# Two-layer transformer with a 32-expert mixture: blocks of 96 and 64 slots in order of load, and another row order for W1 and W3

**Trace summary.** How to read it: one execution, slowest core, us unless ns; L and a number is a source line. 1 busy time by engine, 2 the same in 40 slices (tenths; PEclk the granted TensorE clock), 3 DMA queues, 4 the chain that set the end, 5 groups by cost and what they waited for, 6 DMA issues and landing times.

```text
span 2487.9 us, 42249 instructions
## 1 busy us (share of the span) xinstructions
PE 2159.3 (87%) x16831; PEld 1229.1 (49%) x16831; DVE 666.0 (27%) x1665; ACT 478.8 (19%) x1127; POOL 378.8 (15%) x505
## 2 busy tenths in 40 slices
PE   3888889688958999999993799999968999999991
PEld 3676665465434444444442567767543444444440
DVE  2333444443661100011004511211561110001105
ACT  1222222343001111111113422322201111111111
POOL 0000004100002222222211110010002222222211
PEclk8998999899978999999996899999978999999996
DMA  9643343202044999999995111230445999999983
GB/s 285 198 161 128 119 136 126 82 0 101 26 161 170 382 387 389 385 385 375 392 354 166 37 34 29 55 103 4 177 161 203 380 377 386 383 381 380 371 309 104
DMA packets 273256, 546.32 MB, mean 220 GB/s; under 512 B 28980, under 2 KB 67948, under 8 KB 271776
## 3 DMA queue, kind: packets, MB, share of 16 engines
q1 hardware_dynamic: 250080, 494.29, 55.0%
q0 software_dynamic: 17232, 26.94, 3.3%
q10 hardware_dynamic: 5872, 24.07, 2.8%
HBM read 541.92 MB, written 36.43 MB: 232 GB/s over the span
## 4 chain that ended last, share of the span: by engine, by line
PE 80%; DMA 7%; DVE 6%; issue 3%; ACT 3%; SPq 1%; POOL 1%; ACTq 0%; POOLq 0%; DVEq 0%; PEld 0%; PEldq 0%
PE PB L756 18%; PE PB L764 9%; PE PB L777 9%; PE PB L694 6%; PE PB L781 5%; PE PB L597 4%; PE PB L563 4%; DMA ROWS<-in_w_mod 4%; PE PB L655 3%; PE PB L505 3%; PE PB L581 3%; PE PB L644 2%; PE PB L647 2%; PE PB L458 2%; PE PB L521 2%
## 5 line engine op out<-in xcount | busy, mean ns | idle before, releaser
L756 PE MATMUL PB<-BIG,HT 128*64 128x512 f32 x2048 | 457.0, 599 | 0.0
L756 PEld LDWEIGHTS PB<-BIG,HT 128*64 128x64 f32 x2048 | 142.1, 138 | 270.0 <-issue 270.0
L777 PE MATMUL PB<-BIG,HT 128*64 128x512 f32 x1024 | 233.8, 598 | 1.1 <-ACT HT L1103 1.1
L764 PE MATMUL PB<-BIG,HT 128*32 128x256 f32 x4096 | 234.3, 380 | 0.0
L764 PEld LDWEIGHTS PB<-BIG,HT 128*32 128x32 f32 x4096 | 126.5, 110 | 89.0 <-issue 12.1
L505 PE MATMUL PB<-BIG,HT 128*128 128x256 f32 (+1 forms) x576 | 156.4, 426 | 9.4 <-issue 5.8
L597 PE MATMUL PB<-BIG 128*128 128x128 f32 x1184 | 159.8, 282 | 4.9 <-ACT BIG L1041 4.9
L597 PEld LDWEIGHTS PB<-BIG 128*128 128x128 f32 x1184 | 145.9, 195 | 13.8 <-ACT BIG L1041 8.1
L1684 DVE TENSOR_TENSOR HT<-HT,PB 128x256 f32<-128x256 f32 x64 | 27.0, 421 | 452.5 <-ACT HT L1097 452.5
L1280 POOL DMA_INDIRECT HT<-h_rows,IX x128 | 132.7, 1037 | 77.4 <-POOL IX L1277 53.0
L1289 POOL DMA_INDIRECT expert_rows<-OO,IY x128 | 129.0, 1008 | 74.5 <-POOL IY L1286 52.4
(11 more groups left out here) (214 smaller groups left out, 2384.2 us busy)
## 6 DMA issues: line engine op xcount, KB each, us to landing
BIG<-in_w SPq DMA_DIRECT2D x192, 2048.0 KB, 14.6
ROWS<-in_w_mod SPq DMA_DIRECT2D x20, 2048.0 KB, 8.4
BIG<-in_w_in_odd SPq DMA_DIRECT2D x24, 512.0 KB, 6.2
OO<-expert_rows ACTq DMA_DIRECT2D x10, 1024.0 KB, 4.9
BIG<-in_w_mod SPq DMA_DIRECT2D x4, 2048.0 KB, 18.3
BIG<-in_w_in_even SPq DMA_DIRECT2D x12, 512.0 KB, 6.4
ROWS<-mod_rows SPq DMA_DIRECT2D x12, 512.0 KB, 7.3
h_rows<-OO ACTq DMA_DIRECT2D x10, 512.0 KB, 2.7
```

The source lines that it names most:

```text
L756: last = mm(PB[CA * h:CA * (h + 1), 2 * u, :], XTA[u][:, at:at + CA], W13[u][:, :, k, 256 * h:256 * (h + 1)], start=k == 0, stop=k == KT - 1)
L764: last = mm(PB[CB * q:CB * (q + 1), 2 * u + 1, 0:256], XTB[u][:, at:at + CB], W13[u][:, :, k, P * q:P * (q + 1)], start=k == 0, stop=k == ...
L777: mm(PB[CA * h:CA * (h + 1), 6, :], HTA[u][:, at:at + CA], W2[u][:, f, 512 * h:512 * (h + 1)], start=f == 0, stop=f == 3)
```

**Old kernel.**

- median of 3 runs: 2480.11 us (2477.6 to 2487.79)
- profiled execution, its own time: 2489.64 us
- its span: 2487.9 us
- TensorE busy: 2159.3 us (87%)
- VectorE, ScalarE, GpSimd busy: 27%, 19%, 15%
- moved by DMA: 546.32 MB, mean 220 GB/s
- granted TensorE clock, mean: 0.936
- in the expert stage, 1000 to 1100 us: TensorE busy 100.00 of 100 us, clock 1.00, 384 GB/s
- in the expert stage, 2000 to 2100 us: TensorE busy 100.00 of 100 us, clock 1.00, 384 GB/s

**Computes.**

```python
def hier_moe(h, router_g, router_e, w1, w3, w2):
    ...                          # group by argmax, top 2 of its 8 experts, gates
    for each expert e, its tokens tok_b:      # w1, w3: 1024 x 512, w2: 512 x 1024
        xb = h[tok_b]
        y = (silu(xb @ w1[e]) * (xb @ w3[e])) @ w2[e]
    ...                          # add y * gate to the token's row
```

**Modification.**

1. The chip counts the tokens of every expert and sorts the experts by that count (experts 0 and 1 stay in front, as their weights are loaded before the counts are known). Places 0, 1 and the even ones are wide blocks (96 slots, 17 of them), the odd ones from 3 on are narrow (64 slots, 15 of them). The 17 fullest experts get the wide places. A narrow block has no B half: no `up_b`, no B part of `down`, no B transposes, gather, scatter or copies. Tokens over 64 there go to the overflow blocks.
2. SyncE reads the expert number of each place from a table in SBUF before it issues the loads, from the third expert on, and the first such read waits for the routing.
3. W1 and W3 (and the router weights) are laid out with rows 8p to 8p+7 of a matrix on partition p, where it was rows p, 128+p, 256+p and so on. The normed rows are stored with their columns in the matching order; the VectorE operation that writes them now reads in steps of 8 elements.
4. Routing has more VectorE operations: counts, a comparison of all pairs of experts (32 x 32), the places, and the inverse table.

The diff, cut to its core:

```diff
-                w1 = A["w1"][l].rearrange("e (k p) f -> e p k f", p=P)
-                w3 = A["w3"][l].rearrange("e (k p) f -> e p k f", p=P)
+                w1 = A["w1"][l].rearrange("e (p k) f -> e p k f", p=P)
+                w3 = A["w3"][l].rearrange("e (p k) f -> e p k f", p=P)
                 w2 = A["w2"][l].rearrange("e (k p) f -> e p k f", p=P)
...
+                def expert_of(e):
+                    return sp.value_load(OVI[0:1, l, ds(e, 1)], min_val=0, max_val=NE - 1)
...
+                wait(sp, "routed", l, 1)
+                load_up(2, 0, expert_of(2))
                 with sp.Fori(1, NE // 2 - 1) as i:
                     for u in (1, 0):
                         e = i * 2 + (1 if u else 2)
-                        load_up(e, u)
-                        load_down(e - 1, 1 - u)
+                        load_up(e, u, expert_of(e))
+                        load_down(e - 1, 1 - u, expert_of(e - 1))
...
-                with pe.Fori(0, NE // 2 - 1) as i:
-                    for u in (1, 0):
-                        e = i * 2 + (1 if u else 2)
-                        ...
-                        main_x(e + 1, 1 - u)
-                        main_up_a(e, u)
-                        main_h(e - 1, 1 - u, e + 2)
-                        up_b(u, "up_free")
-                        main_down(e - 1, 1 - u)
+                with pe.Fori(1, NE // 2 - 1) as i:
+                    e, h = i * 2 + 1, i + 1
+                    taken(e, None)
+                    main_x(e + 1, 0, True)
+                    main_up(e, 1, False)
+                    taken(e + 1, h + 1)
+                    main_h(e - 1, 0, h)
+                    main_down(e - 1, 0, h)
+
+                    taken(e + 1, h + 1)
+                    main_x(e + 2, 1, False)
+                    main_up(e + 1, 0, True)
+                    taken(e + 2, None)
+                    main_h(e, 1, None)
+                    up_b(0, "up_free")
+                    main_down(e, 1, None)
...
-                        st.then(v.tensor_tensor(OO[:, t, :], X[:, t, :], ROWS[:, ROW_SC + m, :], ALU.mult))
-                        v.tensor_tensor(OO[:, t, :], OO[:, t, :], ROWS[:, ROW_SH + m, :], ALU.add).then_inc(S("h2"), 1)
+                        st.then(v.tensor_tensor(TMP, X[:, t, :], ROWS[:, ROW_SC + m, :], ALU.mult))
+                        v.tensor_tensor(by_k(OO[:, t, :], True), by_k(TMP, False), by_k(ROWS[:, ROW_SH + m, :], False), ALU.add
+                                        ).then_inc(S("h2"), 1)
...
+                st.then(v.tensor_reduce(COUNT, PB[:, 6, 256:256 + NE * T].rearrange("p (t e) -> p e t", e=NE), AX.X, ALU.add))
+                st.then(v.scalar_tensor_tensor(out=KEY, in0=COUNT, scalar=float(NE), in1=iota, op0=ALU.mult, op1=ALU.subtract))
+                st.then(v.tensor_scalar(KEY[:, 0:FIXED], iota[:, 0:FIXED], -1.0, float(2 * NE * NTOK), ALU.mult, ALU.add))
+                st.then(v.tensor_tensor(CMP, across(KEY), along(KEY), ALU.is_gt))
+                st.then(v.tensor_reduce(KEY, CMP, AX.X, ALU.add))
+                st.then(v.tensor_scalar(BEFORE[:, 0, :], KEY, NH - 0.5, float(CB), ALU.is_ge, ALU.mult))
+                st.then(v.tensor_scalar(PLACE, KEY, 2.0, -2.0, ALU.mult, ALU.add))
+                st.then(v.tensor_tensor(PLACE, PLACE, KEY, ALU.max))
+                st.then(v.scalar_tensor_tensor(out=PLACE, in0=BEFORE[:, 0, :], scalar=-(NE - 3.0) / CB, in1=PLACE, op0=ALU.mult, op1=ALU.add))
...
+                one = CMP[0:1, :, :]
+                st.then(v.tensor_tensor(one, across(PLACE[0:1, :], 1), along(iota[0:1, :], 1), ALU.is_equal))
+                st.then(v.tensor_tensor(one, one, across(iota[0:1, :], 1), ALU.mult))
+                st.then(v.tensor_reduce(COUNT[0:1, :], one, AX.X, ALU.add))
+                st.then(v.tensor_copy(OVI[0:1, l, 0:NE], COUNT[0:1, :]))
+                v.tensor_copy(OVI[0:1, l, NB:NB + 1], END[0:1, NE - 1:NE]).then_inc(S("routed"), 1)
```

More of the change, by code:

```diff
@@ L28 @@
 MUL = (1 << 16) // CAP + 1
-assert all((r * MUL) >> 16 == r // CAP for r in range(NTOK))
-NOV = (2 * NTOK - 1) // CAP
+assert all((r * MUL) >> 16 == r // CAP for r in range(NTOK + CB))
+NOV = 2 * NTOK // CAP
 NB = NE + NOV
+FIXED = 2
+NH = NE // 2 + 1
 EMPTY = 1 << 20
@@ L214, in build, with is_wide, rows_done @@
         ROW_G, ROW_SC, ROW_SH, ROW_LG, ROW_LB = 0, 2, 4, 6, 7
-        LAYER0 = dict(cT=12, cTa=12, cTd=12, chosen=1, down_free=NE + 2, down_loaded0=8 * NE, down_loaded1=8 * NE, gexp=1, gmax=1,
[L218 to L222, removed]
+        def is_wide(e):
+            return e < FIXED or e % 2 == 0
+        def rows_done(e, u):
+            return 16 * e + 32 if u == 0 else 8 * e + 24
+        ROWS_ALL = [rows_done(NE - 2, 0), rows_done(NE - 1, 1)]
+        LAYER0 = dict(cT=12, cTa=12, cTd=12, chosen=1, down_free=NE + 2, down_loaded0=8 * NE, down_loaded1=8 * NE, gexp=1, gmax=1,
+                      h2_stored=16 * NT, h2=NT, hTa=NT, slot_rows=2, table=1, y_scaled=NT, lnf_moved=NT, lnf_done=NT, hxA=NE, hxB=NH, hxT=NE, hxTa=NE, hxTd=NH, ix=NE, iy=NE, tokens=1, lg_out=NT, lg=NT, mix_used=NT, mix=NT, ranks=1,
+                      routed=1, rowsf=64, rows=128, rw_loaded=32, sgA=NE, sgB=NH, texp=1, top2=1,
+                      up1=NH, up_free=NE + 2, up_loaded0=16 * NE, up_loaded1=16 * NE, wo_loaded=32, xTa=NE, xTd=NH,
+                      xT=NT, x_new=NT, xgT=NE, xg0=ROWS_ALL[0], xg1=ROWS_ALL[1], y_all=1, y_a=NE, y_d=NH, y_stored0=ROWS_ALL[0],
+                      y_stored1=ROWS_ALL[1], yg_used=NT, yg0=8 * NT, yg1=8 * NT, ln_ms=NT, ln_root=NT, lnf_ms=NT, lnf_root=NT)
         CREDIT = dict(y_a=1, y_d=1)
@@ L283, in s @@
             def s(self, what):
-                return S(f"att_{what}" if what in UNIT_STEPS else f"{self.name}_{what}")
+                return S(f"att_{what}" if what in UNIT_STEPS else f"{self.family}_{what}")
             def wait(self, eng, what, n):
-                eng.wait_ge(self.s(what), n + (self.before[what] if what in UNIT_STEPS else 0))
+                eng.wait_ge(self.s(what), n + (self.before[what] if what in UNIT_STEPS else self.first))
             def after(self, other):
@@ L386, in experts @@
                         e = i * 2 + (1 if u else 2)
-                        load_up(e, u)
-                        load_down(e - 1, 1 - u)
-                load_up(NE - 1, 1)
-                load_down(NE - 2, 0)
-                load_down(NE - 1, 1)
+                        load_up(e, u, expert_of(e))
+                        load_down(e - 1, 1 - u, expert_of(e - 1))
+                last = expert_of(NE - 1)
+                load_up(NE - 1, 1, last)
+                load_down(NE - 2, 0, expert_of(NE - 2))
+                load_down(NE - 1, 1, last)
                 def block_weights(b, q):
-                    ex = sp.value_load(OVI[0:1, l, ds(b, 1)], min_val=0, max_val=NE - 1)
+                    ex = sp.value_load(OVI[0:1, l, ds(b + NE, 1)], min_val=0, max_val=NE - 1)
                     sp.wait_ge(S("over_free"), q + 1 + l)
@@ L744, in experts, with x_t @@
             def experts(l):
-                def x_t(u, done):
+                def x_t(u, done, wide):
                     for j in range(4):
-                        tr(PB[:, 4, P * j:P * (j + 1)], XGA[u][:, P * j:P * (j + 1)], ident)
-                    for j in range(2):
+                        last = tr(PB[:, 4, P * j:P * (j + 1)], XGA[u][:, P * j:P * (j + 1)], ident)
+                    for j in range(2 if wide else 0):
                         last = tr(PB[:, 5, P * j:P * (j + 1)], XGB[u][:, P * j:P * (j + 1)], ident)
@@ L766, in up_b, with h_t, down @@
                     last.then_inc(S(done), 1)
-                def h_t(u, done):
+                def h_t(u, done, wide):
                     for j in range(2):
-                        tr(PB[:, 4, P * j:P * (j + 1)], HXA[u][:, P * j:P * (j + 1)], ident)
-                    tr(PB[:, 5, 0:P], HXB[u], ident).then_inc(S(done), 1)
-                def down(u, done):
+                        last = tr(PB[:, 4, P * j:P * (j + 1)], HXA[u][:, P * j:P * (j + 1)], ident)
+                    if wide:
+                        last = tr(PB[:, 5, 0:P], HXB[u], ident)
+                    last.then_inc(S(done), 1)
+                def down(u, done, wide):
                     for f in range(4):
@@ L776, in down @@
                             at = P * (f % 2) + CA * (f // 2)
-                            mm(PB[CA * h:CA * (h + 1), 6, :], HTA[u][:, at:at + CA], W2[u][:, f, 512 * h:512 * (h + 1)],
-                               start=f == 0, stop=f == 3)
-                    for f in range(4):
+                            last = mm(PB[CA * h:CA * (h + 1), 6, :], HTA[u][:, at:at + CA], W2[u][:, f, 512 * h:512 * (h + 1)],
+                                      start=f == 0, stop=f == 3)
+                    for f in range(4 if wide else 0):
                         for q in range(4):
@@ L799, in main_down, with main_x, taken, main_up @@
-                def main_down(e, u):
```

(169 more changed lines are left out.)

66 lines of the change are left out of this document (23 added, 43 removed).

**Effect.** Faster: a run takes 3.3% less time than it did.

| | before | after |
|---|---|---|
| median | 2480.93 us (2477.6 to 2487.79, 4 runs) | 2396.49 us (2392.84 to 2412.16, 4 runs) |
| ratio | | 0.9668, 95% interval 0.9647 to 0.9689 |
| profiled execution, its span | 2487.9 us | 2410.4 us |
| TensorE busy | 2159.3 us | 1991.1 us |
| moved by DMA | 546.32 MB in 273256 packets | 546.29 MB in 155690 packets |

The kernel is 84.4 us faster by the medians and 77.5 us faster by the two profiled spans. The same megabytes move, in 57% of the packets.

A forecast was written before the change was run, and what follows sets the result against it. DMA was to bound the expert stages: 54 us less per layer, less about 4.5 us of routing, net 50 us per layer, about 98 in all, giving 2384 us. It predicted 2386 us, 8 times in 10 between 2345 and 2435.

The forecast's parts named there:

- TensorE was the limit before, and would not be after: Expert stages: TensorE never idle at 17.34 us an expert; a wide and narrow pair falls from 34.7 to 28.9 us, DMA limits.
- DMA was nearly as full before: Expert stages before the change: two experts moved 13.42 MB in 34.6 us at 388 GB/s, 17.2 us each.
- DMA would run at 410 GB/s with the larger packets, 16.1 us an expert: Expert stages: W1 and W3 packets grow from 2 KB to up to 16 KB; 6.6 MB an expert at an estimated 410 GB/s.
- Only some 6 us would follow the last weights: End of each expert stage: after 483 us of weight loads, some 6 us for the last narrow down product.
- Routing would cost 4.5 us a layer: Routing: some twelve more VectorE operations ahead of the tables, about 4.5 us per layer.
- The term that was counted: Routing, VectorE operations ahead of the tables: two of 1024 elements take 2.6 us and the small ones 2 us.
- The inverse table (which place holds which expert) hides behind TensorE: Routing: the inverse table hides behind TensorE, so it was left out of the 4.5 us per layer.
- No overflow block would run: Expert stages: the net gain of 50 us per layer, about 98 in all, holds if no block overflows.
- The way to slower, a lower clock on a TensorE that waits: Expert stages: waiting TensorE is granted clock 0.8, a pair takes 36 us, kernel about 2530 us; slower had chance 0.04.
- Near 2440 us if the larger packets brought nothing: Whole kernel: if the larger packets of W1 and W3 bring nothing, it ends near 2440 us.
- some 50 each had been forecast: Each layer: 54 us less in the expert stretch, about 4.5 us more in routing, net 50 us.

**Why the prediction was right, and where its terms were off.**

The main cause of the measured 84 us is that narrow blocks take TensorE off the path in the steady part of each expert stage, and that the new layout of W1 and W3, with its larger packets, raises the rate of the weights, which then is the limit. Neither part does it alone: with the new row order alone the kernel took 2481.7 us (nothing gained), with the sorted narrow blocks alone 2452.9 us (27 us gained), with both 2396.5 us. The 57 us between the last two (56 of them in the two expert stages) come with 392 GB/s becoming 419.

- **TensorE was the limit before, and would not be after.** Right. Before, it was busy 100 of 100 us; after, 92 of 100. The prediction said that the 5.8 us a narrow expert saves on TensorE would not be gained in full, since the weights would then hold it. So it was: with another 4.6 us of matmuls a pair left out of the changed kernel, it gained only 11 us in all, and a pair still took 31.7 us.
- **DMA was nearly as full before.** Right: with the narrow blocks alone, where the weights set the pace, a pair took 34.2 us; before, where TensorE set it, 34.7. The figure named for it, 17.2 us an expert, is no measure of it: 13.42 MB at 388 GB/s are 17.3 us, which is TensorE's own pace over again.
- **DMA would run at 410 GB/s with the larger packets, 16.1 us an expert.** Right in kind, a little low: 419 GB/s, 15.9 us an expert in the steady part. The 410 was chosen between the 399 GB/s of one stretch and its higher slices, so that it came this near owes something to luck. With only two neighbouring rows of W1 and W3 at a time on a partition, packets of 4 KB at most, it was 407 GB/s and the kernel took 2417.2 us; with rows of 2 KB for W1 and W3 it was 392 GB/s.
- **Only some 6 us would follow the last weights.** This was mis-sized. After W1 and W3 of the last expert land at 1269.3 us, its up product, the previous down product, its own down product and the waits between them take until 1288.1 us: 18.8 us. W2 of the last expert is issued at 1268.6 us, because its buffer is only then free, and lands while the up product runs, so it hides. The stretch from the third expert's load (790.5 us) to the end was 497.6 us, against 489 forecast and 543 before: the tail is 12.8 us longer than forecast, the weights came 4.2 us sooner (478.8 us to the landing at 1269.3 us, against 483). In layer 1 18.8 us follow the last landing too, but the weights came 11.3 us sooner (471.7 us, from 1867.8 to 2339.5 us), so the stretch took 490.5 us: near the forecast 489 because two misses cancel.
- **Routing would cost 4.5 us a layer.** Too low: 5.4 us in layer 0 and 9.2 us in layer 1. The term that was counted was sized well: the new VectorE operations ahead of the tables lengthened the path by 4.1 and 4.0 us, and the two comparisons of 32 x 32 took 1.24 and 1.23 us. Not counted were the last add of the normed rows, which went from 1225 to 2018 ns as its reads now step over 8 elements; the landing of a gather just before the first up product, 2.7 or 2.8 us where it was 2.1, for a cause that no run here shows; and in layer 1 the inverse table, below, and a gap of 3.03 us ahead of GpSimd's first gather where it was 0.90. Before, then after:

```profile
1871.80 1.12 POOL L1280 DMA_INDIRECT HT<-h_rows,IX  x1 [0.90 <-POOL IX L1277]
1845.48 1.11 POOL L1324 DMA_INDIRECT HT<-h_rows,IX  x1 [3.03 <-issue]
```

  That gap is in layer 1 of every kernel run here that has narrow blocks, and in none without; the profile shows nothing that it waits for, and its cause stays open.
- **The inverse table (which place holds which expert) hides behind TensorE.** Only in layer 0, where the chain runs through the tables' matmuls up to 765.4 us. In layer 1, with 16 pairs of those matmuls for 24, the last ends at 1838.1 us and VectorE is still in the inverse table, about 1.7 us longer, as the timeline of the changed kernel shows:

```profile
1837.72 0.41 PE L758 MATMUL PB<-HT 128*128 128x48 f32 x1
...
1838.31 1.21 DVE L1738 TENSOR_REDUCE OO<-OO 1x32 f32<-1x1024 f32 x1
1839.55 0.17 DVE L1739 CAST OVI<-OO 1x32 int32<-1x32 f32 x1
...
1839.83 0.18 DVE L1744 TENSOR_SCALAR OO<-PB 128x48 f32<-128x48 f32 x1
```
- **No overflow block would run.** Right: 1024 up matmuls in each layer, 32 for each of 32 experts.
- **The way to slower, a lower clock on a TensorE that waits.** It did not matter: the granted clock was 0.99 to 1.00 in the steady part. With the old row order and narrow blocks it fell to 0.95, with less TensorE work to 0.93, so the effect exists, but there the weights set the pace and hid it.
- **Near 2440 us if the larger packets brought nothing.** The kernel with narrow blocks and the old row order is that case, and took 2452.9 us.

Together: 94.4 us gained in the experts, 14.6 lost in routing, which leaves 79.8 us; less 5.5 us lost ahead of routing in that run, plus 3.2 us gained between and after these stages (the last block is narrow and has no second down product, which took 1.91 us in each layer before): 77.5 us, the difference of the profiled spans. Net of routing the layers gained 38.9 and 40.9 us, where some 50 each had been forecast. The medians differ by 84.4 us, where 94 had been forecast, from 2480.1 to 2386 us. The forecast's own sum is a little loose: twice 49.5 us is 99 and not 98, and gives 2381 us, not 2384 or 2386.

**What to carry to other kernels.**

When two resources are nearly level (here TensorE at 17.3 us an expert and the transfers at 17.1, as the narrow blocks alone show), relieving one moves the limit by a per cent or so; look for the pair of changes that relieves both, and forecast the result from the second one's best rate. A cheap way to relieve a queue that streams weights is to let each partition read neighbouring rows: the order of a contraction is free to choose as long as both operands follow it. Here the other operand's new order cost one slower add in the path, 0.8 us a layer. Count separately what comes after the last load lands, since it shrinks only with the work, not with the rate.

**What the runs showed of the hardware.**

A packet of the weights' queue cost 103.7 ns at 2439 bytes, 159.2 ns at 3972 and 297.7 ns at 7731: by a line through these three means, an estimate, a fixed part of some 13 to 15 ns beside 27 to 28 bytes a ns, enough to separate 392 from 419 GB/s although no packet of the weights is under 2 KB. The number of separate places in memory that a partition reads for one matrix (8, 4 and 1) changed together with the size, and no run separates the two. The Trainium skill, "DMA: Bandwidth & Descriptors", section "Why small descriptors are slow (HBM only)", names a fixed overhead per packet of about 3 cycles, which would be 3.5 ns, an estimate, if they are cycles of that page's 850 MHz fabric. The trace agrees that there is a fixed part, and has it larger. The same page, "Where 436 GB/s comes from", has about 358 GB/s per core as what binds transfers between HBM and SBUF, 435 as the ceiling of the fabric, and 425 as measured with transfers of 16 MB. One core alone on this chip held 419 GB/s, so 358 did not bind here, and the measurement lies near the other two.

A VectorE add of 128 x 1024 float32 took 1225 ns with neighbouring elements and 2018 ns when it read both operands in steps of 8 elements (32 bytes) and wrote in order. With both reads in steps of 2 elements (8 bytes), in the kernel that has two neighbouring rows of W1 and W3 at a time on a partition, it took 1225 ns again. The lines of the changed kernel and of that one (shortest, median, longest ns):

```profile
L1625 DVE TENSOR_TENSOR OO<-BIG,ROWS x10: 1993/2018/2027, 636.0 to 1802.8; 128x1024 f32<-128x1024 f32 x10
L1627 DVE TENSOR_TENSOR OO<-BIG,ROWS x10: 1224/1225/1226, 619.7 to 1797.2; 128x1024 f32<-128x1024 f32 x10
```

The Trainium skill, "SBUF — State Buffer", section "Door 1: The DMA port swizzle (why `[64,N]` ≈ `[32,N]`)", says that SBUF is read in lines of 16 bytes, that two reads from a line are enough for the full rate, and that each step to a new line costs. The traces agree: steps of 8 bytes cost nothing, and steps of 32 bytes in both operands take 1.65 times the time.
